# The compression step of a hybrid attention block: two taps of one group in the 128 rows, its input prepared earlier, its selection matmuls dropped

## The chip, the cores and the metric

One Trainium2 chip, one core of it. The metric is the device time of one execution in microseconds (us); lower is better. The kernel before takes 944.27 us (median of three runs, 944.01 to 944.28).

## The reference, cut to what matters

One layer (512 tokens, 1024 channels, float32): RMSNorm, one wide projection, three token mixers (A: softmax attention with a forget gate, "fox"; B: a short gated convolution; C: native sparse attention, "NSA"), a gated merge, then a gated feed-forward with a convolution and a last RMSNorm. The change touches the part of C that compresses keys and values. Two groups of 64 channels each are cut into 31 overlapping blocks of 32 tokens, one block every 16 tokens, and every block goes through a small MLP:

```
blk = groups(t)[:, :, cmp_idx]                      # (group, block, 32 taps, 64)
blk = (blk + pe).reshape(b, G, n_cmp, CMP_LEN * dh) # 2048 inputs per block
return jax.nn.gelu(blk @ w1) @ w2                   # w1 is 2048 x 64, w2 is 64 x 64
```

It is done once for keys (`b=0`) and once for values (`b=1`). The compressed keys then score against the queries with an ALiBi bias, which is where a table of distances (`alibi`) comes in; the same table serves the two other NSA branches.

## The kernel before, in words

Every engine has its own instruction list, and semaphores order them. All large products are done with weights split into a high and a low part: SP loads a 128x1024 weight tile (`raw`), ACT makes the high part (`w_hi`, L954 or L959), POOL the low part (`w_lo`, `split_lo`, L544), and PE runs a `project` (L634 to L636: 8 steps of 3 matmuls). Two slots are used in turn, so tile n is split while tile n-1 is multiplied. The order of the tiles is written out by hand.

The fox stage is a loop over four pairs of heads (`fox_pair`; the last one is written out as `fox_pair(PAIRS - 1, True)`). In one pair PE runs: projection n+1 (keys), projection n+2, the scores (L670), projections n+3, n+4, n+5, the transposes of the softmax (L690), projection n+6, and the product with the values (L709, L710). DVE follows it: `k_lo` (L1217, from projection n+1), then it waits for the scores, adds biases and takes maxima (L1235, the "masks"), writes `neg_mx` (L1333), on which ACT's exponentials wait (L968). ACT splits tile n+5 (L959) behind the first four exponentials, and POOL's `split_lo` of that tile waits for ACT. POOL's list in one pair is: splits n+1 and n+2, `f_diag` (L596), split n+3, four copies of values (`vp`, L606), splits n+4, n+5, n+6. Projection n+5 of the last pair yields `nk` number 3; `nk` number 0 and 1, the inputs of the compression, are written in pairs 0 and 1 (`nk_hi` by ACT, `nk_lo` by DVE).

Behind the last pair comes the compression:

- PE runs the projection of tile N_CMP+1, then waits for `cz_ready`. DVE, after its last work on pair 3 (L1364), fills `cz` (memsets L1376, sums `nk_hi + nk_lo` L1378, position columns L1382). `cz[:, b, r, :]` has the 128 channels of both groups in its rows and 66 columns: 32 half-blocks of group 0, 32 of group 1, two columns of position values; where a row and a column belong to different groups stands a zero.
- For each b, PE multiplies 16 times (r = 0 to 15) with `cz` as stationary and `w1` as moving operand (128 columns: first half of the taps, second half of the taps), into a bank of 66 rows (L795).
- DVE copies the bank to `hid_f` (L1390), and PE adds the two halves, shifted by one block, and the position part by multiplying with a selection matrix `sel` (L803). ACT applies GELU (L1074), between two loads of its function table (L1069, L1075).
- PE runs projection N_NSA, then the second layer of the MLP (L808, L813), projection N_NSA+1, and the scores of the first NSA branch (L670), which wait for `q_lo` (L1217) of DVE and for `cmp_lo`.
- POOL makes the distance table `alibi` with two iotas (L620) and one select (L623) only after it has waited for four semaphores, the last of them `cmp_done` (L813's); its split of tile N_NSA+2 stands behind that. DVE scales the table (L1400) behind its small work on the compression, and `q_lo` stands behind the scaling.

`cz`, `sel`, `hid_f` and `hid_k` lie where the softmax tile `p_f` lies, and `alibi` lies where tiles of the fox stage lie; so both are filled only once these are free.

Of the kernel before, what the change touches and what calls it, by code (L numbers as in the profile page):

```python
# [24 lines left out]
SEQ = 512  # L25
HEAD_DIM = 64
# [89 lines left out]
def hybrid_block(nc, x, norm_mix_g, w_in, b_in, cmp_pe_k, cmp_w1_k, cmp_w2_k, cmp_pe_v, cmp_w1_v,  # L116
# [13 lines left out]
    with ExitStack() as ctx:  # L130
        def sb(name, shape, dt=F, scope=ctx):
            return scope.enter_context(nc.sbuf_tensor(name, shape, dt))

        def sem(name):
            return ctx.enter_context(nc.semaphore(name))
# [44 lines left out]
        with ExitStack() as s:  # L180

            cz = sb("cz", [P128, 2, CMP_STRIDE, CZ_W], F, s)


            sel = sb("sel", [CZ_W, 2, 2 * N_BLK], F, s)
            hid_f = sb("hid_f", [CZ_W, 2, 2, HEAD_DIM], F, s)
            hid_k = sb("hid_k", [HEAD_DIM, 2 * N_BLK], F, s)
        with ExitStack() as s:  # L190
# [18 lines left out]
        kc_lo = sb("kc_lo", [P128, 2 * N_BLK], R, att)  # L209
        vc = sb("vc", [64, P128], R, att)  # L210

        with ExitStack() as s:
            fv_hi = sb("fv_hi", [P128, QT, BR_W], R, s)
            fv_lo = sb("fv_lo", [P128, QT, BR_W], R, s)
            vp = sb("vp", [P128, 2, QT, P128], R, s)
            k_hi = sb("k_hi", [P128, SEQ], R, s)
            k_lo = sb("k_lo", [P128, SEQ], R, s)
            f_bias = sb("f_bias", [P128, 2, SEQ], F, s)
            f_diag = sb("f_diag", [P128, 2, QT, P128], F, s)
            tri = sb("tri", [P128, P128], F, s)  # L220
            conv_b = sb("conv_b", [P128, SEQ], F, s)
            conv_c = sb("conv_c", [P128, SEQ], F, s)
            conv_t = sb("conv_t", [P128, SEQ + 2], F, s)
            conv_u = sb("conv_u", [P128, SEQ], F, s)
            lg_t = sb("lg_t", [P128, QT, V2_W - V2_V], F, s)
            vb = sb("vb", [P128, BR_W + V2_W], F, s)

            w1 = sb("w1", [P128, 2, CMP_STRIDE, 2, HEAD_DIM], F, s)
            w2k = sb("w2k", [HEAD_DIM, 2, P128], F, s)
            w2v = sb("w2v", [HEAD_DIM, HEAD_DIM], F, s)  # L230
            hid_v = sb("hid_v", [HEAD_DIM, 2, 2 * N_BLK], F, s)

        with ExitStack() as s:
            g_c = sb("g_c", [P128, KT, SEQ], F, s)
            mix = sb("mix", [P128, KT, SEQ], F, s)
            c_hi = sb("c_hi", [P128, PAIRS, SEQ], R, s)
            c_lo = sb("c_lo", [P128, PAIRS, SEQ], R, s)
            g_a = sb("g_a", [P128, SEQ], F, s)
            g_b = sb("g_b", [P128, SEQ], F, s)
            alibi = sb("alibi", [P128, 2, SEQ], F, s)  # L240


            o_s = sb("o_s", [P128, SEQ], F, s)
            o_t = sb("o_t", [P128, SEQ], F, s)
        att.close()
# [69 lines left out]
        pv_done = sem("pv_done")  # L315
        o_hi_done = sem("o_hi_done"); o_lo_done = sem("o_lo_done")
        o_saved = sem("o_saved"); o_sum = sem("o_sum"); o_mid = sem("o_mid")
        cz_ready = sem("cz_ready"); hid_done = sem("hid_done"); hid_ready = sem("hid_ready"); sel_ready = sem("sel_ready"); hid_sum = sem("hid_sum")
        gelu_done = sem("gelu_done")
        cmp_done = sem("cmp_done"); cmp_hi = sem("cmp_hi"); cmp_lo = sem("cmp_lo")  # L320
        c_scored = sem("c_scored"); c_step = sem("c_step"); c_exp = sem("c_exp")
# [37 lines left out]
        def _(sp):  # L359
# [93 lines left out]
            def fox_loads(i, last):  # L453
                n = N_FOX + 6 * i
                def load_w1(b):

                    for g in range(2):
                        for h in range(2):
                            sp.dma_start(w1[64 * g:64 * g + 64, b, ds(4 * i, 4), h, :],
                                         (cmp_w1_k, cmp_w1_v)[b][0].rearrange("(h r d) m -> h d r m", h=2, d=HEAD_DIM)[h, :, ds(4 * i, 4), :]) \  # L460
                                .then_inc(w1_loaded, 16)

                sp.wait_ge(masked, i + 1)
                sp.dma_start(f_bias[:, :, :], cum_dram[ds(2 * i, 2), :].rearrange("(o h) n -> o h n", o=1)
                             .to_broadcast([P128, 2, SEQ])).then_inc(fbias_loaded, 16)
                load8(n + 2, 1, w_k, O_CB + P128 * i)
                load8(n + 3, 0, w_k, O_CC + P128 * i)
                load_w1(0)
                load8(n + 4, 1, w_k, O_CX + P128 * i)
                load_w1(1)  # L470

                load8(n + 5, 0, w_k, O_KC + P128 * i + P128 * ((i + 1) // 4))
                if last:
                    load8(N_CMP, 1, w_k, O_GC + P128 * 4)
                    load8(N_CMP + 1, 0, w_k, O_GC + P128 * 5)
                else:
                    load8(n + 6, 1, w_k, O_FQ + P128 + P128 * i)
                    load8(n + 7, 0, w_k, O_FK + P128 + P128 * i)
# [62 lines left out]
        def _(pool):  # L541
# [70 lines left out]
            for n in range(N_CMP + 1, N_NSA + 2):  # L612
                split_lo(n % 2, n)

            pool.wait_ge(masked, PAIRS + 1)
            pool.wait_ge(pv_done, PAIRS + 1)
            pool.wait_ge(conv_lo, PAIRS + 1)
            pool.wait_ge(cmp_done, 2)
            for a in range(2):
                pool.iota(alibi[:, a, :], [[1, SEQ]], base=P128 - SEQ, channel_multiplier=-1,  # L620
                          allow_small_or_imprecise_dtypes=True).then_inc(alibi_ready, 1)
# [9 lines left out]
        def _(pe):  # L631
# [158 lines left out]
            project((N_CMP + 1) % 2, 1, N_CMP + 1, Z_CMP[1])  # L790
            pe.wait_ge(w1_loaded, 16 * (3 + 8 * PAIRS))
            for b in range(2):
                pe.wait_ge(cz_ready, 3 * b + 3)
                for r in range(CMP_STRIDE):
                    mm = pe.matmul(S[b][0:CZ_W, 0:P128], cz[:, b, r, :], w1[:, b, r, :, :].rearrange("p h m -> p (h m)"),  # L795
                                   start=(r == 0), stop=(r == CMP_STRIDE - 1))
                mm.then_inc(hid_done, 1)

            pe.wait_ge(sel_ready, 2)
            for b in range(2):  # L800
                pe.wait_ge(hid_ready, b + 1)
# [142 lines left out]
        def _(act):  # L944
# [124 lines left out]
            act.activation(act_cell[:, 1:2], eps_c[:, :], ACT.Gelu_apprx_tanh)  # L1069
            for b, dst in enumerate(([(hid_k[:, :], slice(0, 2 * N_BLK))],  # L1070
                                     [(hid_v[:, g, N_BLK * g:N_BLK * g + N_BLK], slice(N_BLK * g, N_BLK * g + N_BLK)) for g in range(2)])):
                act.wait_ge(hid_sum, b + 1)
                for d, cols in dst:
                    act.activation(d, S[2 + b][0:64, cols], ACT.Gelu_apprx_tanh).then_inc(gelu_done, 1)  # L1074
            act.activation(act_cell[:, 2:3], eps_c[:, :], ACT.Exp)  # L1075

            def nsa_q(i):
# [136 lines left out]
        def _(dve):  # L1214
# [101 lines left out]
            def fox_pair(i, last):  # L1316
                T = T_FOX + 6 * i
                dve.wait_ge(k_hi_done, i + 1)
                sub_lo(k_lo[:, :], Z[1][:, :], cols1[:, ds(C_FK + i, 1)], k_hi[:, :], z_free[1])

                dve.wait_ge(diag_ready, 2 * i + 2)
                dve.wait_ge(consts, N_CONST)
                for a, t in score_at:
# [48 lines left out]
            dve.wait_ge(pv_done, PAIRS + 1)
            dve.wait_ge(z_free[1], Z_CMP[1])
            for b, pe_col, pe_cols in ((0, C_PEK, cols1), (1, C_PEV, cols2)):
                for g in range(2):
                    dve.memset(cz[64 * g:64 * g + 64, b, :, N_BLK * (1 - g):N_BLK * (2 - g)], 0.0)  # L1376
                    rows = slice(64 * g, 64 * g + 64)
                    dve.tensor_tensor(cz[rows, b, :, N_BLK * g:N_BLK * g + N_BLK],  # L1378
                                      nk_hi[rows, b, :].bitcast(F).rearrange("p (c r) -> p r c", r=CMP_STRIDE),
                                      nk_lo[rows, b, :].bitcast(F).rearrange("p (c r) -> p r c", r=CMP_STRIDE), ALU.add) \  # L1380
                        .then_inc(cz_ready, 1)
                dve.tensor_copy(cz[:, b, :, 2 * N_BLK:CZ_W],  # L1382
                                pe_cols[:, pe_col:pe_col + CMP_LEN].rearrange("p (h r) -> p r h", h=2)).then_inc(cz_ready, 1)

            for h in range(2):
                dve.tensor_scalar(sel[:, h, :], ident[0:CZ_W, h:h + 2 * N_BLK], ident[0:CZ_W, 2 * N_BLK + h:2 * N_BLK + h + 1],
                                  None, ALU.add).then_inc(sel_ready, 1)
            for b in range(2):
                dve.wait_ge(hid_done, b + 1)
                dve.tensor_copy(hid_f[:, b, :, :], S[b][0:CZ_W, 0:P128].rearrange("p (h m) -> p h m", h=2)).then_inc(hid_ready, 1)  # L1390
            dve.wait_ge(cmp_hi, 1)
            dve.tensor_tensor(kc_lo[:, :], S[4][:, 0:2 * N_BLK], kc_hi[:, :].bitcast(F), ALU.subtract).then_inc(cmp_lo, 1)
            for a in range(2):
# [1 line left out]
                dve.wait_ge(cmp_hi, 2 + a)  # L1395
                dve.tensor_tensor(vc[rows, others], O[rows, cols], vc[rows, cols].bitcast(F), ALU.subtract).then_inc(cmp_lo, 1)

            dve.wait_ge(alibi_ready, 3)
            for a in range(2):
                dve.tensor_scalar(alibi[:, a, :], alibi[:, a, :], 0.5 ** (1 + 4 * a) / SCALE, None, ALU.mult).then_inc(alibi_scaled, 1)  # L1400
            dve.wait_ge(alibi_scaled, 2)

            with dve.Fori(0, PAIRS) as i:
# [211 lines left out]
```

## Time and profile before

| | |
|---|---|
| median of 3 runs | 944.27 us (944.01 to 944.28) |
| the profiled execution | 944.58 us, span of its instructions 942.9 us |
| PE busy (matmul) | 918.1 us, 97% of the span |
| DVE, ACT, POOL busy | 494.7, 372.9, 377.8 us |
| granted TensorE clock | 0.997 of full speed |

Times in the rows are microseconds from the start of the span. A busy PE means that matmuls are in flight. A row of the timeline gives the start, the time from start to end of the merged instructions, the engine, the line, the operation, the tiles written and read, and in brackets how long the engine was idle before it and what ended that.

### The profile page before, as it was taken

The page shows a single profiled execution, that of the slowest core. Times are in us where ns is not written, and L with a number is a line of the kernel's source. Part 1 is how long each engine was busy: PE and PEld are TensorE (multiplying, and loading weights), DVE is VectorE, ACT ScalarE, POOL GpSimd, SP SyncE. Part 2 cuts the span into 40 slices and gives each one's busy share as a digit, 9 for nine tenths or more (in the row PEclk, how much of TensorE's full clock was granted, in tenths as well). Part 3 has the DMA queues.
Part 4 walks back from the last instruction along what each step waited for, and adds up shares of the span by engine and source line. Part 5 has one row for each costly group of instructions (what it writes and reads, how often), then busy time and mean ns, then how long its engine had stood idle before and what let it go on. Part 6 is the DMA issues. An engine that isn't in the chain of part 4 may idle for free.

```text
span 942.9 us, 13884 instructions
## 1 busy us (share of the span) xinstructions
PE 918.1 (97%) x4488; PEld 760.1 (81%) x4488; DVE 494.7 (52%) x958; ACT 372.9 (40%) x646; POOL 377.8 (40%) x195
## 2 busy tenths in 40 slices
PE   6999999998999999999999999999999999999995
PEld 5888888887788888888887887888888888888884
DVE  4336464575555754656557576666666666200005
ACT  6445454353443543455443334333333333211123
POOL 4454454442323333323233444444444444444440
PEclk9999999999999999999999999999999999999998
DMA  6353334332122323213153323333333333222322
GB/s 183 94 153 103 101 106 110 98 88 67 46 68 67 86 51 88 67 44 89 45 178 90 90 88 91 89 89 105 95 89 108 92 89 109 92 89 89 103 97 90
DMA packets 149311, 87.56 MB, mean 93 GB/s; under 512 B 24719, under 2 KB 139805, under 8 KB 149285
## 3 DMA queue, kind: packets, MB, share of 16 engines
q1 hardware_dynamic: 149285, 87.23, 32.0%
q8 instruction: 15, 0.25, 0.1%
q14 instruction: 11, 0.09, 0.0%
HBM read 85.09 MB, written 2.11 MB: 92 GB/s over the span
## 4 chain that ended last, share of the span: by engine, by line
PE 59%; issue 30%; POOL 7%; DVE 2%; ACT 1%; DMA 1%; POOLq 0%; SPq 0%; DVEq 0%
PE z_bank L634 14%; PE z_bank L636 14%; PE z_bank L635 14%; POOL w_lo L544 7%; PE s_bank L636 4%; PE s_bank L634 3%; PE s_bank L635 3%; PE s_bank L690 1%; PE s_bank L670 1%; DMA x_in<-in_x 1%; PE o_bank L636 1%; PE o_bank L635 1%; PE o_bank L634 1%; DVE cz L1378 1%; PE s_bank L795 0%
## 5 line engine op out<-in xcount | busy, mean ns | idle before, releaser
L544 POOL TENSOR_TENSOR w_lo<-raw,w_hi 128x1024 fp32r<-128x1024 f32 (+1 forms) x145 | 355.2, 2450 | 529.9 <-ACT w_hi L959 434.1
L634 PE MATMUL z_bank<-h_hi,w_hi 128*128 128x512 f32 x768 | 302.4, 394 | 0.8 <-POOL w_lo L544 0.8
L636 PE MATMUL z_bank<-h_hi,w_lo 128*128 128x512 f32 x768 | 299.3, 390 | 0.0
L635 PE MATMUL z_bank<-h_lo,w_hi 128*128 128x512 f32 x768 | 299.0, 389 | 0.0
L959 ACT ACTIVATE w_hi<-raw 128x1024 fp32r<-128x1024 f32 x119 | 125.5, 1055 | 190.6 <-PE z_bank L636 190.5
L634 PEld LDWEIGHTS z_bank<-h_hi,w_hi 128*128 128x128 f32 x768 | 144.2, 188 | 32.5 <-POOL w_lo L544 2.2
L636 PEld LDWEIGHTS z_bank<-h_hi,w_lo 128*128 128x128 f32 x768 | 144.1, 188 | 30.6
L635 PEld LDWEIGHTS z_bank<-h_lo,w_hi 128*128 128x128 f32 x768 | 144.2, 188 | 29.1 <-issue 0.2
L1545 DVE SCALAR_TENSOR_TENSOR u_c<-u_t,cols,u_c 128x512 f32<-128x512 f32 x44 | 63.6, 1446 | 25.4 <-ACT u_c L1179 22.2
L968 ACT ACTIVATE p_f<-p_f,neg_mx 128x128 f32<-128x128 f32 (+1 forms) x96 | 52.6, 550 | 45.1 <-DVE neg_mx L1413 29.5
L1559 DVE TENSOR_TENSOR x<-s_bank,x 128x512 f32<-128x512 f32 x5 | 3.5, 692 | 114.1 <-PE s_bank L636 114.1
L1554 DVE TENSOR_TENSOR act_lo<-u_c,act_hi 128x512 f32 x22 | 42.0, 1907 | 20.0 <-ACT act_hi L1184 20.0
L634 PE MATMUL z_bank<-br_hi,w_hi 128*128 128x512 f32 x128 | 51.4, 401 | 0.0
L636 PE MATMUL z_bank<-br_hi,w_lo 128*128 128x512 f32 x128 | 50.6, 396 | 0.0
L635 PE MATMUL z_bank<-br_lo,w_hi 128*128 128x512 f32 x128 | 50.4, 394 | 0.0
L1235 DVE CUSTOM_DVE_ANT_0 p_f<-s_bank,alibi 128x384 f32<-128x384 f32 (+2 forms) x64 | 27.2, 485 | 42.5 <-PE s_bank L710 26.0
L636 PE MATMUL s_bank<-act_hi,w_lo 128*128 (+1 forms) x110 | 43.9, 399 | 0.0
L635 PE MATMUL s_bank<-act_lo,w_hi 128*128 (+1 forms) x110 | 43.4, 394 | 0.0
L634 PE MATMUL s_bank<-act_hi,w_hi 128*128 (+1 forms) x110 | 43.1, 392 | 0.0
L1181 ACT ACTIVATE u_c<-u_c 128x512 f32<-128x512 f32 x22 | 13.9, 632 | 70.8 <-DVE u_c L1545 70.8
L1226 DVE TENSOR_TENSOR pt_lo<-s_bank,pt_hi 128x512 fp32r<-128x512 f32 x60 | 36.9, 680 | 5.8 <-PE s_bank L690 5.8
L954 ACT ACTIVATE w_hi<-raw 128x1024 fp32r<-128x1024 f32 (+2 forms) x26 | 26.8, 1030 | 31.5 <-PE s_bank L636 17.6
(306 smaller groups left out, 1314.3 us busy)
## 6 DMA issues: line engine op xcount, KB each, us to landing
raw<-in_w_in SPq DMA_DIRECT2D x112, 256.0 KB, 3.2
raw<-in_w_up SPq DMA_DIRECT2D x88, 256.0 KB, 3.1
raw<-in_w_down SPq DMA_DIRECT2D x44, 256.0 KB, 2.9
raw<-in_w_o SPq DMA_DIRECT2D x16, 256.0 KB, 3.2
x_in<-in_x SPq DMA_DIRECT2D x4, 512.0 KB, 5.4
f_bias<-cum_scratch SPq DMA_DIRECT2D x4, 512.0 KB, 4.5
raw<-in_w_br_a SPq DMA_DIRECT2D x8, 256.0 KB, 3.1
raw<-in_w_br_b SPq DMA_DIRECT2D x8, 256.0 KB, 3.3
```

What stands on the lines that cost most here:

```text
L544: pool.tensor_tensor(w_lo[:, slot, 0:wide], raw[:, slot, 0:wide], w_hi[:, slot, 0:wide].bitcast(F), ALU.subtract) \
L634: pe.matmul(out, w[0], r[0], start=first, stop=False)
L635: pe.matmul(out, w[0], r[1], start=False, stop=False)
L636: return pe.matmul(out, w[1], r[0], start=False, stop=last)
L954: act.activation(w_hi[:, slot, 0:wide], raw[:, slot, 0:wide], ACT.Copy).then_inc(hi_split, 1)
L959: act.activation(w_hi[:, slot, :], raw[:, slot, :], ACT.Copy).then_inc(hi_split, 1)
L968: act.activation(t, t, ACT.Exp, bias=neg_mx[:, a, i:i + 1], accum_out=p_sum[:, a, i:i + 1]).then_inc(exp_done, 1)
L1181: act.activation(u_c[:, :], u_c[:, :], ACT.Silu).then_inc(u_silu, 1)
L1226: dve.tensor_tensor(dst, src, hi.bitcast(F), ALU.subtract).then_inc(pt_lo_done, 1)
L1235: return dve.tensor_tensor_reduce(p_f[:, a, P_OFF[i] + k0:P_OFF[i] + k1], S[bank][:, col + k0:col + k1], bias, SCALE, -3e38, ALU.add, ALU. ...
L1545: dve.scalar_tensor_tensor(u_c[:, :], u_t[:, tap:SEQ + tap], cols2[:, ds(C_FFN + FT * tap + i, 1)], u_c[:, :], ALU.mult, ALU.add).then_inc ...
L1554: dve.tensor_tensor(act_lo[:, i, :], u_c[:, :], act_hi[:, i, :].bitcast(F), ALU.subtract).then_inc(act_lo_done, 1)
```

## The change

Three things are changed together.

1. The layout of the product. `cz` holds two taps of one group in its 128 rows (rows 0 to 63 tap r, rows 64 to 127 tap r+8), so there are no zeros, and 8 steps do for 16. `w1` holds each weight once instead of twice. `w1` becomes the stationary operand (128 columns), `cz` the moving one (66 columns); the result is 128x66 in banks 1 and 2. The two halves are added by DVE (`hid_s`, `hid_t`, `hid_b`), and the position part goes in as ACT's bias. The selection matrix, its matmuls and `hid_f` are gone.
2. `cz` has its own memory. DVE fills it in the last fox pair, between `k_lo` and the masks: for each b, two times (sum of group 0, sum of group 1, copy of positions).
3. `alibi` has its own memory. POOL makes it right behind the split of tile N_NSA+1 without the four waits; DVE scales it ahead of the copies `hid_s` instead of behind the compression.

```diff
-            pool.wait_ge(masked, PAIRS + 1)
-            pool.wait_ge(pv_done, PAIRS + 1)
-            pool.wait_ge(conv_lo, PAIRS + 1)
-            pool.wait_ge(cmp_done, 2)
             for a in range(2):
                 pool.iota(alibi[:, a, :], [[1, SEQ]], base=P128 - SEQ, channel_multiplier=-1,
...
-                pe.wait_ge(cz_ready, 3 * b + 3)
-                for r in range(CMP_STRIDE):
-                    mm = pe.matmul(S[b][0:CZ_W, 0:P128], cz[:, b, r, :], w1[:, b, r, :, :].rearrange("p h m -> p (h m)"),
-                                   start=(r == 0), stop=(r == CMP_STRIDE - 1))
+                pe.wait_ge(cz_ready, 6 * b + 6)
+                for r in range(HALF_R):
+                    mm = pe.matmul(S[1 + b][:, 0:CZ_W], w1[:, b, r, :, :].rearrange("p h m -> p (h m)"), cz[:, b, r, :],
+                                   start=(r == 0), stop=(r == HALF_R - 1))
                 mm.then_inc(hid_done, 1)
-
-            pe.wait_ge(sel_ready, 2)
-            for b in range(2):
-                pe.wait_ge(hid_ready, b + 1)
-                for h in range(2):
-                    mm = pe.matmul(S[2 + b][0:64, 0:2 * N_BLK], hid_f[:, b, h, :], sel[:, h, :], start=(h == 0), stop=(h == 1))
-                mm.then_inc(hid_sum, 1)
...
-                act.wait_ge(hid_sum, b + 1)
+                act.wait_ge(hid_sum, 2 * b + 2)
                 for d, cols in dst:
-                    act.activation(d, S[2 + b][0:64, cols], ACT.Gelu_apprx_tanh).then_inc(gelu_done, 1)
+                    act.activation(d, hid_t[:, b, cols], ACT.Gelu_apprx_tanh, bias=hid_b[:, b:b + 1]).then_inc(gelu_done, 1)
...
+                if last:
+                    dve.wait_ge(z_free[1], Z_FOX[1] + 3 * i + 1)
+                    for b, pe_col, pe_cols in ((0, C_PEK, cols1), (1, C_PEV, cols2)):
+                        for s in range(2):
+                            to = slice(64 * s, 64 * s + 64)
+                            for g in range(2):
+                                rows = slice(64 * g, 64 * g + 64)
+                                hi, lo = (t[rows, b, :].bitcast(F).rearrange("p (c s r) -> p s r c", s=2, r=HALF_R)[:, s, :, :] for t in (nk_hi, nk_lo))
+                                dve.tensor_tensor(cz[to, b, :, N_BLK * g:N_BLK * g + N_BLK], hi, lo, ALU.add).then_inc(cz_ready, 1)
+                            dve.tensor_copy(cz[to, b, :, 2 * N_BLK:CZ_W],
+                                            pe_cols[0:64, pe_col:pe_col + CMP_LEN].rearrange("p (h s r) -> p s r h", h=2, s=2)[:, s, :, :]) \
+                                .then_inc(cz_ready, 1)
...
+            dve.wait_ge(alibi_ready, 3)
+            for a in range(2):
+                dve.tensor_scalar(alibi[:, a, :], alibi[:, a, :], 0.5 ** (1 + 4 * a) / SCALE, None, ALU.mult).then_inc(alibi_scaled, 1)
             for b in range(2):
                 dve.wait_ge(hid_done, b + 1)
-                dve.tensor_copy(hid_f[:, b, :, :], S[b][0:CZ_W, 0:P128].rearrange("p (h m) -> p h m", h=2)).then_inc(hid_ready, 1)
+                dve.tensor_copy(hid_s[:, b, :], S[1 + b][64:P128, 0:CZ_W]).then_inc(hid_ready, 1)
+            for b in range(2):
+                dve.wait_ge(hid_ready, b + 1)
+                dve.tensor_tensor(hid_t[:, b, :], S[1 + b][0:64, 0:2 * N_BLK], hid_s[:, b, 1:2 * N_BLK + 1], ALU.add).then_inc(hid_sum, 1)
+                dve.tensor_tensor(hid_b[:, b:b + 1], S[1 + b][0:64, 2 * N_BLK:2 * N_BLK + 1], hid_s[:, b, 2 * N_BLK + 1:CZ_W], ALU.add).then_inc(hid_sum, 1)
```

The old filling of `cz` and `sel` behind the last pair (L1372 to L1387) and the old scaling (L1398 to L1400) are gone. The loads of `w1` stay four per b and pair, each of half the size.

## Rows read from the trace of the kernel before

**Rows 1.** The page: busy time, share of the span and instructions of each engine.

```profile
PE 918.1 (97%) x4488; PEld 760.1 (81%) x4488; DVE 494.7 (52%) x958; ACT 372.9 (40%) x646; POOL 377.8 (40%) x195
```

**Rows 2.** Timeline of PE from the last projection before the compression to the NSA scores.

```profile
222.47 0.39 PE L636 MATMUL z_bank<-h_hi,w_lo 128*128 128x512 f32 x1
224.71 3.68 PE L795 MATMUL s_bank<-w,cz 128*66 128x128 f32 x32 [1.85 <-DVE cz L1382]
229.33 3.71 PE L795 MATMUL s_bank<-w,cz 128*66 128x128 f32 x32 [0.94 <-DVE cz L1382]
232.97 0.89 PE L803 MATMUL s_bank<-sel,hid_f 66*64 66x64 f32 x8
233.80 0.50 PE L634 MATMUL z_bank<-h_hi,w_hi 128*128 128x512 f32 x1
...
239.46 0.63 PE L808 MATMUL s_bank<-hid_k,w2k 64*128 64x32 f32 x4
...
240.39 0.50 PE L634 MATMUL z_bank<-h_hi,w_hi 128*128 128x512 f32 x1
...
245.74 0.39 PE L636 MATMUL z_bank<-h_hi,w_lo 128*128 128x512 f32 x1
247.05 0.51 PE L670 MATMUL s_bank<-nk_hi,q_hi 64*128 64x256 f32 x2 [0.92 <-DVE q_lo L1217]
```

**Rows 3.** Timeline of PE, the transposes of pair 3: stationary and moving 128 columns.

```profile
207.03 2.34 PE L690 MATMUL s_bank<-ident,p_f 128*128 128x128 f32 x20
```

**Rows 4.** The tile cz (duration min/median/max in ns); DVE and POOL at its last sum.

```profile
L1378 DVE TENSOR_TENSOR cz<-nk_hi,nk_lo x4: 911/1066/2477, 221.6 to 226.6; 64x512 f32<-64x512 f32 x4
226.59 2.48 DVE L1378 TENSOR_TENSOR cz<-nk_hi,nk_lo 64x512 f32<-64x512 f32 x1
224.61 3.54 POOL L544 TENSOR_TENSOR w_lo<-raw,w_hi 128x1024 fp32r<-128x1024 f32 x1 [5.55 <-ACT w_hi L954]
```

**Rows 5.** Timeline of POOL in pair 3: splits n+3, n+4, n+5 and the value copies.

```profile
184.75 2.39 POOL L544 TENSOR_TENSOR w_lo<-raw,w_hi 128x1024 fp32r<-128x1024 f32 x1 [3.01 <-ACT w_hi L959]
187.09 0.74 POOL L606 CAST vp<-fv_hi 128x256 fp32r x2
...
190.25 2.41 POOL L544 TENSOR_TENSOR w_lo<-raw,w_hi 128x1024 fp32r<-128x1024 f32 x1 [1.73 <-ACT w_hi L959]
197.54 2.40 POOL L544 TENSOR_TENSOR w_lo<-raw,w_hi 128x1024 fp32r<-128x1024 f32 x1 [4.88 <-ACT w_hi L959]
```

**Rows 6.** ACT, POOL and DVE around the compression: table loads, distance table, q_lo.

```profile
225.84 0.20 ACT L1069 ACTIVATE act_cell<-eps_c 128x1 f32<-128x1 f32 x1
234.19 1.28 ACT L1075 ACT_TABLE_LOAD   x1
240.62 1.08 POOL L620 IOTA alibi<- 128x512 f32 x2 [12.48 <-PE o_bank L813]
241.86 1.06 POOL L623 TENSOR_SCALAR_AFFINE_SELECT alibi<-alibi 128x1024 f32<-128x1024 f32 x1
242.96 2.96 DVE L1400 TENSOR_SCALAR alibi<-alibi 128x512 f32<-128x512 f32 x2 [1.01 <-POOL alibi L623]
246.24 0.75 DVE L1217 SCALAR_TENSOR_TENSOR q_lo<-z_bank,cols,q_hi 128x512 fp32r<-128x512 f32 x1 [0.33 <-DVE alibi L1400]
```

**Rows 7.** Timeline of DVE in pair 3, between k_lo and the masks.

```profile
183.76 0.75 DVE L1217 SCALAR_TENSOR_TENSOR k_lo<-z_bank,cols,k_hi 128x512 fp32r<-128x512 f32 x1 [2.55 <-ACT k_hi L962]
189.86 0.06 DVE L1244 MEMSET wait_cell<- 128x1 f32 x1 [5.36 <-PE s_bank L670]
```

**Rows 8.** DVE and POOL where both want SBUF operands, in a later stage.

```profile
559.71 0.68 DVE L1527 TENSOR_TENSOR x_sq<-x 128x512 f32<-128x512 f32 x1
560.43 2.77 DVE L1530 TENSOR_TENSOR x_acc<-x_acc,x_sq 128x512 f32<-128x512 f32 x1
559.97 2.68 POOL L544 TENSOR_TENSOR w_lo<-raw,w_hi 128x1024 fp32r<-128x1024 f32 x1 [3.35 <-ACT w_hi L954]
```

**Rows 9.** Timeline of PE: first matmul of projection n+5 in pair 3.

```profile
201.58 0.39 PE L634 MATMUL z_bank<-h_hi,w_hi 128*128 128x512 f32 x1
```

More of the change, by code:

```diff
@@ L105 @@
 CZ_W = 2 * N_BLK + 2
+HALF_R = CMP_STRIDE // 2
 P_LEN = [P128 * (i + 1) for i in range(QT)]
@@ L180, in hybrid_block @@
         with ExitStack() as s:
[L184 to L190, printed above, removed]
             p_f = sb("p_f", [P128, 2, P_ALL], F, s)
@@ L210, in hybrid_block @@
         vc = sb("vc", [64, P128], R, att)
+        cz = sb("cz", [P128, 2, HALF_R, CZ_W], F, att)
+        hid_s = sb("hid_s", [HEAD_DIM, 2, CZ_W], F, att)
+        hid_t = sb("hid_t", [HEAD_DIM, 2, 2 * N_BLK], F, att)
+        hid_b = sb("hid_b", [HEAD_DIM, 2], F, att)
+        hid_k = sb("hid_k", [HEAD_DIM, 2 * N_BLK], F, att)
+        alibi = sb("alibi", [P128, 2, SEQ], F, att)
         with ExitStack() as s:
@@ L226, in hybrid_block @@
             vb = sb("vb", [P128, BR_W + V2_W], F, s)
-            w1 = sb("w1", [P128, 2, CMP_STRIDE, 2, HEAD_DIM], F, s)
+            w1 = sb("w1", [P128, 2, HALF_R, 2, HEAD_DIM], F, s)
             w2k = sb("w2k", [HEAD_DIM, 2, P128], F, s)
@@ L239, in hybrid_block @@
             g_b = sb("g_b", [P128, SEQ], F, s)
-            alibi = sb("alibi", [P128, 2, SEQ], F, s)
             o_s = sb("o_s", [P128, SEQ], F, s)
@@ L317, in hybrid_block @@
         o_saved = sem("o_saved"); o_sum = sem("o_sum"); o_mid = sem("o_mid")
-        cz_ready = sem("cz_ready"); hid_done = sem("hid_done"); hid_ready = sem("hid_ready"); sel_ready = sem("sel_ready"); hid_sum = sem("hid_sum")
+        cz_ready = sem("cz_ready"); hid_done = sem("hid_done"); hid_ready = sem("hid_ready"); hid_sum = sem("hid_sum")
         gelu_done = sem("gelu_done")
@@ L455, in load_w1 @@
                 def load_w1(b):
-                    for g in range(2):
+                    for s in range(2):
                         for h in range(2):
-                            sp.dma_start(w1[64 * g:64 * g + 64, b, ds(4 * i, 4), h, :],
-                                         (cmp_w1_k, cmp_w1_v)[b][0].rearrange("(h r d) m -> h d r m", h=2, d=HEAD_DIM)[h, :, ds(4 * i, 4), :]) \
-                                .then_inc(w1_loaded, 16)
+                            sp.dma_start(w1[64 * s:64 * s + 64, b, ds(2 * i, 2), h, :],
+                                         (cmp_w1_k, cmp_w1_v)[b][0].rearrange("(h s r d) m -> h s d r m", h=2, s=2, d=HEAD_DIM)
+                                         [h, s, :, ds(2 * i, 2), :]).then_inc(w1_loaded, 16)
                 sp.wait_ge(masked, i + 1)
@@ L1319, in fox_pair @@
                 sub_lo(k_lo[:, :], Z[1][:, :], cols1[:, ds(C_FK + i, 1)], k_hi[:, :], z_free[1])
+                if last:
+                    dve.wait_ge(z_free[1], Z_FOX[1] + 3 * i + 1)
+                    for b, pe_col, pe_cols in ((0, C_PEK, cols1), (1, C_PEV, cols2)):
+                        for s in range(2):
+                            to = slice(64 * s, 64 * s + 64)
[6 more added lines that the diff above has]
+                                .then_inc(cz_ready, 1)
                 dve.wait_ge(diag_ready, 2 * i + 2)
@@ L1370, in _ @@
             fox_pair(PAIRS - 1, True)
[L1372 to L1387, printed above, removed]
+            dve.wait_ge(alibi_ready, 3)
+            for a in range(2):
+                dve.tensor_scalar(alibi[:, a, :], alibi[:, a, :], 0.5 ** (1 + 4 * a) / SCALE, None, ALU.mult).then_inc(alibi_scaled, 1)
             for b in range(2):
                 dve.wait_ge(hid_done, b + 1)
-                dve.tensor_copy(hid_f[:, b, :, :], S[b][0:CZ_W, 0:P128].rearrange("p (h m) -> p h m", h=2)).then_inc(hid_ready, 1)
+                dve.tensor_copy(hid_s[:, b, :], S[1 + b][64:P128, 0:CZ_W]).then_inc(hid_ready, 1)
[3 more added lines that the diff above has]
+                dve.tensor_tensor(hid_b[:, b:b + 1], S[1 + b][0:64, 2 * N_BLK:2 * N_BLK + 1], hid_s[:, b, 2 * N_BLK + 1:CZ_W], ALU.add).then_inc(hid_sum, 1)
             dve.wait_ge(cmp_hi, 1)
@@ L1396, in _ @@
                 dve.tensor_tensor(vc[rows, others], O[rows, cols], vc[rows, cols].bitcast(F), ALU.subtract).then_inc(cmp_lo, 1)
-            dve.wait_ge(alibi_ready, 3)
-            for a in range(2):
-                dve.tensor_scalar(alibi[:, a, :], alibi[:, a, :], 0.5 ** (1 + 4 * a) / SCALE, None, ALU.mult).then_inc(alibi_scaled, 1)
             dve.wait_ge(alibi_scaled, 2)
```

## The prediction, made before the changed kernel was run

> **What bounds the kernel now.** I read the page first, for which engine fills the span. PE is busy for 918.1 of 942.9 us [rows 1], so a change pays if it takes matmul time off PE or closes one of its few gaps, and costs if it opens a new one. Next I read PE's own timeline around the compression, since that is where the edit is. The reader should look there at the starts and at the brackets [rows 2]. The last projection's last matmul starts at 222.47, the next projection at 233.80. In these 11.33 us lie two waits for `cz` (1.85 and 0.94 us), two groups of 16 matmuls (3.68 and 3.71 us) and the selection (0.89 us). Then a projection and the small matmuls to 240.39, another projection, and one more wait, 0.92 us, for `q_lo` before the scores at 247.05. Third, I read DVE and POOL in the last fox pair, where the filling of `cz` goes, and followed from the masks which PE step waits for them.
>
> **Product and waits (gain).** The trace shows each of the 16 matmuls as two records, 32 in all. Their pace is (3.68 - 0.27)/31 = 0.11 us, with 66 stationary and 128 moving columns. After the change 8 matmuls per b are 16 records, with 128 stationary and 66 moving columns. That shape is nowhere in the trace. Nearest are the transposes with 128 and 128, at (2.34 - 0.27)/19 = 0.109 us [rows 3], and the second layer with 128 stationary and 32 moving columns, (0.63 - 0.27)/3 = 0.12 us for a record [rows 2]. So fewer moving columns don't make a record shorter when 128 are stationary. I take 0.111; the bounds are 0.055 (time halves with the moving columns: another 1.8 us of gain) and 0.12 (0.3 us less). 32 records in one run make 3.55 us. Before them, by the step from projection to small matmuls (last matmul at 239.14 by the 0.227 us pace, small ones at 239.46), 0.32 us; behind them 0.2. The next projection starts at 222.47 + 0.32 + 3.55 + 0.1 = 226.45, not at 233.80: 7.35 us earlier. Both waits for `cz` are gone in it, since `cz` is ready some 25 us before, and so is the selection, because PE now goes straight to projection N_NSA.
>
> **What must come in time behind it.** The second layer would now start at 226.45 + 5.66 = 232.11 [rows 2], and needs both GELUs. ACT is through with the first table load at 226.0, since its work follows the end of the projection at 222.9, as before. POOL's split of tile N_NSA+1 starts at 224.61 and lasted 3.54 us only because DVE's sum of `cz` was in its way [rows 4]; alone it is 2.40 [rows 5]. So iotas and select [rows 6] run from 227.05 to 229.4, and DVE scales the table by 230.2: two operations of 0.42, with no POOL work beside them (the 2.96 us in [rows 6] is one that waited for a split). Copies, sums and bias sums are six small DVE operations of 0.15 to 0.25 us, so the first GELU can start at 231.0 and the last ends at 231.7. Slack at PE: 0.4 to 1 us. Cost nothing; if that cover is gone, each us of lateness is a us.
> ACT then loads the exponential's table, 1.28 us, and only then makes `q_hi`: at 233.2, 1 us later than projection N_NSA would allow. Behind it come a split of 1.05, `kc_hi`, `vc`, then DVE's three small subtractions, and `q_lo` ends at 236.5. The scores need it at 245.74 + 0.32 - 7.35 = 238.7. So the 0.92 us wait for `q_lo`, whose cause is that DVE scaled `alibi` late and against POOL [rows 6], goes: scores at 238.7 instead of 247.05, **8.3 us** in all. POOL's split of tile N_NSA+2 moves from 242.9 to about 235; its load and SP's next ones move ahead with it. `w1` loads of half the size are in no wait of PE's. I put them at zero, 0.3 us either way.
>
> **The filling of cz in the last pair (cost).** Looks free: DVE is idle from 184.51 to the masks at 189.86 [rows 7]. The eight sums are 64x256 each. The four old ones, 64x512, took 0.91 to 1.10 alone [rows 4]; with 0.16 of fixed time in 1.03, half the elements make 0.60, and 0.53 from start to start. Alone: 0.6 + 7 x 0.53 + four copies of 0.1 = 4.7 us, so done at 189.3. But POOL works in the same stretch: split n+3 from 184.75, four value copies until 188.5, split n+4 from 190.25 [rows 5]. And DVE operations with both operands in SBUF do not run beside a POOL operation: in [rows 8] the sum that starts at 560.43, while a split holds on, takes 2.77 us instead of 0.68; the split itself, issued at 559.97, ends at 562.65, that is 2.26 us after the DVE operation in front (ends 560.39) let go. The last sum of `cz` did the same, 2.48 us, ending 0.92 behind the split [rows 4]. So each waits for the other's current instruction, and then it is its turn.
> The Trainium skill (page "SBUF — State Buffer", section "Who interferes with whom") states this rule, and it speaks against the change: a DVE instruction with two SBUF inputs contends with a GpSimd instruction that reads SBUF, and whoever is first holds the pair for the whole instruction. By it the four value copies block too, for which this trace has no row; with the copies left out the sum below would be 1.2 us less.
> From 184.57 on DVE and POOL take turns. DVE: 0.60 + 7 x 0.48 (0.92 less half of the elements, [rows 4]) + 0.1 = 4.1 us. POOL: 2.26 for split n+3, four copies at 0.30 (0.74 for two, less the overlap), and, since only five or six sums are done by 190.25, split n+4 as well, 2.26: 5.7 us. DVE is done at 184.57 + 4.1 + 5.7 = 194.4, and the masks start 4.5 us late. Bounds: 0 (no blocking, 189.3) and 6 us (gaps of 0.16 behind every sum as well).
> What waits for the masks: `neg_mx`, ACT's first four exponentials, then ACT's split of tile n+5, then POOL's, 197.54 to 199.94 [rows 5]. PE starts projection n+5 at 201.58 [rows 9]. Slack 1.64, less 0.08 for the semaphore: 1.56 us. A stall of 4.5 - 1.56 = **2.9 us** comes, at projection n+5. Later steps have more slack: the transposes are at 207.03 [rows 3] + 2.9, while DVE's second normalisation would end near 206.2; tile n+6 is split by 208 for 212. So no second stall. Bounds of the stall: 0 and 4.4.
>
> **Sum.** 8.3 - 2.9 = 5.4 us less. In the profiled execution's terms 944.58 - 5.4 = 939.2, on a span of 937.5; that execution was 0.3 above the median of 944.27, so for the median 938.9. The rest of the kernel is PE at work without gaps, so it moves earlier as it is.
>
> **Rivals.**
> 1. *No blocking in the last pair* (DVE keeps its place, or sums are faster). Masks within 1.5 us of their old time, no stall at n+5: 944.3 - 8.3 = 936.0. For it: 4.7 us of work in 5.36 us of idle time. Against it: [rows 8] and the 2.48 in [rows 4].
> 2. *The GELU chain becomes the bound as well.* `alibi` now stands ahead of `hid_s` on DVE, and 0.4 us of slack is little. If POOL's iotas come 2 us later (its split held up), PE waits about 1.5 us at L808, on top of the 2.9: 940.4. For it: five engine changes in a row, and a new 1 us delay of `q_hi`. Against it: POOL has nothing else between 227.0 and 233.
> 3. *Slower than before:* DVE in pair 3 so late that the stall at n+5 eats all. Price: a us per us beyond 1.56; it decides from 8.3 + 1.56 = 9.9 us of lateness of the masks. For that each of the twelve operations would have to lose some 0.8 us to POOL. At 12 us late: 944.3 - 8.3 + 10.4 = 946.4. Against it: POOL has only 5.7 us of work to put in the way.
> 4. *The product isn't shorter* (128x66 records at 0.22, load and stream one after the other): 3.55 more, 942.4. Against it: [rows 3].
>
> **Chances and range.** Forecast, a stall of 1.5 to 4 us at n+5 and the rest as reckoned (937.5 to 940): 0.62. Rival 1: 0.17. Rival 2: 0.10. Rival 4: 0.03. Rival 3: 0.04; the remaining 0.04 is for what moves less than 0.2% (1.9 us, about what a measurement of this kernel can tell from no change) for a cause that I don't see. Range 935.8 to 940.8: from rival 1 to the worst stall of 4.4 us (940.4) and most of rival 2. Faster 0.92, same 0.04, slower 0.04.
>
> **What would show it.** Right: no idle time ahead of the 32 records of the product; about 3.6 us for them; projection N_NSA about 4 us behind the last matmul of the one before; no wait for `q_lo` ahead of the scores; one new wait of PE for `w_lo` at projection n+5 of pair 3, 2 to 4 us; sums of `cz` with a median near 0.6 us and two or more with over 2 us; masks at 193 to 195. Wrong: masks at 190 and no wait there (then 936); a wait of PE at L808 (then the GELU chain is late); records of the product at 0.055 or 0.2 us.

## The result, and the profile after

The changed kernel takes 940.72 us (median of 8 runs, 939.89 to 942.48) against 944.27 (8 runs): ratio 0.9964, 95% interval [0.9955, 0.9974]. By the ratio that is 3.4 us less, where 5.4 were forecast; the interval lets it be 2.5 to 4.2. The forecast range (935.8 to 940.8) was too narrow at its upper end: the median lies just inside it, and the time by the ratio, 944.27 x 0.9964 = 940.9, just outside.

The profiled execution took 940.64 us, with a span of 938.9. PE's timeline over the edited stretch answers [rows 2], [rows 3] and [rows 9]. The columns are those of the rows before; the three matmuls of a `project` are now L629 to L631.

```profile
200.74 0.39 PE L631 MATMUL z_bank<-h_hi,w_lo 128*128 128x512 f32 x1
204.56 0.79 PE L629 MATMUL z_bank<-h_hi,w_hi 128*128 128x512 f32 x1 [3.44 <-POOL w_lo L543]
205.15 0.63 PE L630 MATMUL z_bank<-h_lo,w_hi 128*128 128x512 f32 x1
205.58 0.63 PE L631 MATMUL z_bank<-h_hi,w_lo 128*128 128x512 f32 x1
...
211.65 2.35 PE L685 MATMUL s_bank<-ident,p_f 128*128 128x128 f32 x20
...
227.09 0.39 PE L631 MATMUL z_bank<-h_hi,w_lo 128*128 128x512 f32 x1
227.32 3.68 PE L790 MATMUL s_bank<-cz,w 128*128 128x66 f32 x32
230.81 0.48 PE L629 MATMUL z_bank<-h_hi,w_hi 128*128 128x512 f32 x1
...
236.46 0.63 PE L796 MATMUL s_bank<-hid_k,w2k 64*128 64x32 f32 x4
...
242.73 0.39 PE L631 MATMUL z_bank<-h_hi,w_lo 128*128 128x512 f32 x1
243.05 0.51 PE L665 MATMUL s_bank<-nk_hi,q_hi 64*128 64x256 f32 x2
```

The gains are all there. From the last matmul before the compression to the next projection it is 230.81 - 227.09 = 3.72 us, where it was 11.33: 7.61 less. From there to the scores it is 12.24, where it was 13.25: 1.01 less, and no bracket stands at 243.05. The loss is in the first four rows. Projection n+5 would have followed at 200.97 (0.227 us behind the last matmul); it starts at 204.56, 3.59 us late. Then its matmuls start 0.43 us apart instead of 0.227, and from its start to the transposes it takes 7.09 us instead of 5.45, another 1.64. The table of stretches (its length, then the busy us and instructions of PE, weight loads, DVE, ACT and POOL, then the granted clock, the DMA share and GB/s) says what kind of slowness that is:

```profile
204.50:211.65 7.15, 7.09 (x24) 5.67 (x25) 6.14 (x10) 2.01 (x4) 2.39 (x2) 0.77 0.59 141
211.65:227.30 15.65, 15.65 (x85) 13.57 (x84) 9.67 (x13) 7.41 (x12) 4.81 (x2) 1.00 0.26 71
```

A mean clock of 0.77 in a stretch that starts slow and ends at the normal pace: 1.2 GHz first, 2.4 GHz later. The account of the two spans closes: -0.61 (this execution was ahead by that already at `k_lo`, 183.15 against 183.76), +3.59, +1.64, -7.61, -1.01 = -4.00 = 938.9 - 942.9. Without the 0.61, which stems from before the edited stretch, that is 3.39 us less, the measured 3.4.

Where the 3.59 come from, on DVE and POOL (answering [rows 7] and [rows 5]):

```profile
183.15 0.75 DVE L1205 SCALAR_TENSOR_TENSOR k_lo<-z_bank,cols,k_hi 128x512 fp32r<-128x512 f32 x1 [2.56 <-ACT k_hi L950]
183.93 3.35 DVE L1317 TENSOR_TENSOR cz<-nk_hi,nk_lo 64x256 f32<-64x256 f32 x2
187.31 0.27 DVE L1318 COPY cz<-cols 64x16 f32<-64x16 f32 x1
187.62 1.51 DVE L1317 TENSOR_TENSOR cz<-nk_hi,nk_lo 64x256 f32<-64x256 f32 x2
189.16 0.27 DVE L1318 COPY cz<-cols 64x16 f32<-64x16 f32 x1
189.46 3.33 DVE L1317 TENSOR_TENSOR cz<-nk_hi,nk_lo 64x256 f32<-64x256 f32 x2
...
194.53 0.29 DVE L1223 CUSTOM_DVE_ANT_0 p_f<-s_bank,f_diag 128x128 f32<-128x128 f32 x1
184.13 2.67 POOL L543 TENSOR_TENSOR w_lo<-raw,w_hi 128x1024 fp32r<-128x1024 f32 x1 [3.00 <-ACT w_hi L947]
186.76 1.14 POOL L605 CAST vp<-fv_hi 128x256 fp32r x2
187.85 1.55 POOL L605 CAST vp<-fv_lo 128x256 fp32r x2
189.64 2.69 POOL L543 TENSOR_TENSOR w_lo<-raw,w_hi 128x1024 fp32r<-128x1024 f32 x1 [0.24 <-ACT w_hi L947]
```

DVE and POOL take turns: two pairs of sums last 3.35 and 3.33 us instead of 1.27, each with a whole split of POOL inside; POOL's splits and copies are longer by 0.3 to 0.8. The masks start at 194.53, 5.28 us after their old place (189.86 - 0.61).

### The profile page after: what moved, and what is told of

Read it like the earlier page. It is cut to its first block, busy times and chain, and to the rows that moved or that the text cites. A ratio compares the mean times of both kernels' runs of the same rounds, so it can differ in the third digit from the quotient of the medians.

```text
span 938.9 us, 13804 instructions
## 1 busy us (share of the span) xinstructions
PE 914.4 (97%) x4448; PEld 756.3 (81%) x4448; DVE 495.2 (53%) x962; ACT 373.2 (40%) x646; POOL 378.1 (40%) x195
## 4 chain that ended last, share of the span: by engine, by line
issue 42%; PE 41%; POOL 13%; ACT 2%; DVE 1%; DMA 1%; POOLq 0%; SPq 0%; DVEq 0%
POOL w_lo L543 11%; PE z_bank L629 10%; PE z_bank L631 10%; PE z_bank L630 10%; PE s_bank L631 3%; PE s_bank L630 3%; PE s_bank L629 3%; POOL f_diag L595 1%; POOL vp L605 1%; PE o_bank L631 1%; DMA x_in<-in_x 1%; PE o_bank L630 1%; PE o_bank L629 1%; ACT w_hi L942 0%; DVE y_out L1573 0%
## 5 line engine op out<-in xcount | busy, mean ns | idle before, releaser
L629 PE MATMUL z_bank<-h_hi,w_hi 128*128 128x512 f32 x768 | 303.3, 395 | 4.3 <-POOL w_lo L543 4.3
L631 PE MATMUL z_bank<-h_hi,w_lo 128*128 128x512 f32 x768 | 299.7, 390 | 0.0
L629 PEld LDWEIGHTS z_bank<-h_hi,w_hi 128*128 128x128 f32 x768 | 144.6, 188 | 36.6 <-POOL w_lo L543 6.0
L631 PEld LDWEIGHTS z_bank<-h_hi,w_lo 128*128 128x128 f32 x768 | 144.5, 188 | 30.5
L629 PE MATMUL z_bank<-br_hi,w_hi 128*128 128x512 f32 x128 | 51.4, 401 | 0.0
L631 PE MATMUL z_bank<-br_hi,w_lo 128*128 128x512 f32 x128 | 50.6, 395 | 0.0
L631 PE MATMUL s_bank<-act_hi,w_lo 128*128 (+1 forms) x110 | 43.9, 399 | 0.0
L629 PE MATMUL s_bank<-act_hi,w_hi 128*128 (+1 forms) x110 | 43.1, 392 | 0.0
```

Of the source, the lines that this page charges most:

```text
L629: pe.matmul(out, w[0], r[0], start=first, stop=False)
L631: return pe.matmul(out, w[1], r[0], start=False, stop=last)
```

## The experiments

The theory: the early filling makes the masks late because DVE and POOL take turns; that makes PE wait at n+5, and behind the wait its clock is at half speed. Rivals: the loss comes from elsewhere in the change; DVE simply has too much to do; the slow matmuls lack data. Each run was timed beside the kernel before on the same chip (944.15 to 944.19 us there).

**e1: the same work in two other places.** The filling in two halves, where DVE is idle and POOL mostly too.

```diff
                 dve.tensor_scalar(neg_mx[:, :, :], mx[:, :, :], -1.0, None, ALU.mult).then_inc(neg_ready, 1)
+                if last:
+                    fill_cz(0)
...
                 pt_low(i)
+                if last:
+                    fill_cz(1)
```

> The changed kernel with the same filling of cz cut in two: b=0 behind neg_mx of the last fox pair, b=1 behind its last pt_lo. In both places DVE was idle for 2.4 and 3.2 us and POOL has no work for most of it. Theory (the early filling delays the masks because sums and POOL take turns; that stalls PE at projection n+5, and the stall brings the clock down): no wait of PE at n+5, clock at full speed throughout, masks at 189 to 190, and all 8.6 us of the gain stay: 935.7 us, ratio 0.991. Rival (the loss comes from elsewhere: from the new memory places, from the product, from the alibi order): near 940.7, as the changed kernel.

Measured: 936.15 us, ratio 0.9912 [0.9897, 0.9927]; span 934.2 with the clock at 0.997. This is the fastest version here: 8.0 us below the kernel before, 4.6 below the change. DVE's timeline in the two places, and PE's at the product:

```profile
193.98 1.27 DVE L1311 TENSOR_TENSOR cz<-nk_hi,nk_lo 64x256 f32<-64x256 f32 x2
195.28 0.17 DVE L1312 COPY cz<-cols 64x16 f32<-64x16 f32 x1
...
216.19 3.36 DVE L1311 TENSOR_TENSOR cz<-nk_hi,nk_lo 64x256 f32<-64x256 f32 x2
...
222.58 3.68 PE L790 MATMUL s_bank<-cz,w 128*128 128x66 f32 x32
```

In the first place two sums take 1.27 us. In the second one sum still waits out a split of POOL (3.36 for two), and it costs nothing, since PE comes to `cz` only at 222.58 and doesn't wait. So the same twelve operations cost nothing or about 5 us by where they stand.

**e2 and e5: the same place and count, with operands from PSUM.** First only the second operand of the sums, then the small copies too. e2 leaves out the low part of `nk`, e5 the position values as well, so only their times count.

```diff
+                                lo = O[rows, :].rearrange("p (c s r) -> p s r c", s=2, r=HALF_R)[:, s, :, :]
                                 dve.tensor_tensor(cz[to, b, :, N_BLK * g:N_BLK * g + N_BLK], hi, lo, ALU.add).then_inc(cz_ready, 1)
```

> The changed kernel with the second operand of the eight sums of cz read from a PSUM bank instead of nk_lo, in the same place, with the same count and shape; what is left out is the low part of nk in the compression's input. Theory (two SBUF operands contend with POOL): the sums take 0.6 us each and none takes over 1 us, POOL's split n+3 and the value copies take their 2.40 and 0.37 us again, masks at 189 to 190, no wait of PE at n+5: 935.7 us, ratio 0.991. Rival (eight sums and four copies are simply too much DVE work for the gap, or the strided reads are slow by themselves): masks at 193 or later, 939 to 941.

> As e2_psum_operand, and the four copies of position values (64x16) read from the same PSUM bank as well; left out: the low part of nk and the position values. In e2 the sums ran freely (1.2 us for two), but two of the four copies took 1.3 and 1.4 us, each until POOL's split was through, and PE still waited 1.1 us. Theory (every DVE operation that reads only SBUF here waits for POOL, a 16-element copy too): all twelve operations run freely, the filling is done by 189.6 to 190, masks at most 0.5 us late, no wait of PE at n+5, time 935.8 to 936.3. Rival (the copies are late for a reason of their own, such as waiting for the sums' writes): copies of over 1 us again and 937.3, as e2.

Measured: e2 937.31 us, 0.9923 [0.9908, 0.9939]; e5 936.21 us, 0.9910 [0.9895, 0.9925]. The tile `cz` in the changed kernel, in e2 and in e5 (duration min/median/max in ns, first and last start in us), for e2 also PE at projection n+5:

```profile
L1317 DVE TENSOR_TENSOR cz<-nk_hi,nk_lo x8: 592/678/2708, 183.9 to 193.7; 64x256 f32<-64x256 f32 x8
L1318 DVE COPY cz<-cols x4: 167/219/271, 187.3 to 194.3; 64x16 f32<-64x16 f32 x4
```
```profile
L1318 DVE TENSOR_TENSOR cz<-nk_hi,o_bank x8: 581/596/610, 184.5 to 190.7; 64x256 f32<-64x256 f32 x8
L1319 DVE COPY cz<-cols x4: 169/736/1386, 185.8 to 191.4; 64x16 f32<-64x16 f32 x4
202.86 0.50 PE L629 MATMUL z_bank<-h_hi,w_hi 128*128 128x512 f32 x1 [1.15 <-POOL w_lo L543]
```
```profile
L1318 DVE TENSOR_TENSOR cz<-nk_hi,o_bank x8: 587/590/608, 185.3 to 190.3; 64x256 f32<-64x256 f32 x8
L1319 DVE COPY cz<-o_bank x4: 168/168/169, 186.6 to 190.9; 64x16 f32<-64x16 f32 x4
```

With one operand in PSUM no sum takes over 0.61 us, in the middle of POOL's work, and POOL's split n+3 is back at 2.39. So it isn't the number or the stride of the operations. My expectation for e2 missed one thing: two of the copies, of 16 elements a row from SBUF to SBUF, now took 1.39 and 1.30 us, because they met POOL's splits; PE still waited 1.15 us. With these read from PSUM as well (e5) the whole filling took 5.8 us, the wait at n+5 was gone, and the time is that of e1.

**e3 and e4: the wait kept, PE kept at work in it.** PE's last pair is written out in both; e3 has 15 spare matmuls ahead of projection n+5.

```diff
+                for _ in range(warm):
+                    pe.matmul(O[:, :], h_hi[:, 0, 0:P128], h_hi[:, 0, :], start=True, stop=True)
                 project(0, 1, n + 5, Z_FOX[1] + z + 2)
```

> The changed kernel with PE's last fox pair written out and 15 spare matmuls (128x512, about 0.227 us each, 3.4 us) put into bank O just ahead of projection n+5 of that pair, where PE otherwise waits 3.6 us for w_lo. Theory (the drop of the granted clock to half behind the wait is caused by the idle PE, and costs 1.64 us on its own): clock 1.00 in the whole stretch, projection n+5 takes 5.45 us instead of 7.09, time 940.7 - 1.6 = 939.1, ratio 0.9945. Rival (the clock falls for another reason, or the slow matmuls are slow for want of operands): 940.7 or later.

> Control for e3_warm: the changed kernel with PE's last fox pair written out in the same way and no spare matmuls. Both theories: nothing changes, 940.7 us, ratio 0.9964, stall of 3.6 us at n+5 and a clock at half speed behind it. If this one is faster by itself, the difference of e3_warm to it counts, not that to the changed kernel.

Measured: e3 939.28 us (938.72 to 939.72), 0.9948 [0.9934, 0.9962]; e4 940.66 us (939.59 to 942.26), 0.9964 [0.9951, 0.9978]. The medians are 1.4 us apart, and e3's five times are closer together. The intervals overlap, so the pair alone doesn't carry it. In e3 the spare matmuls fill the wait, and the projection behind them takes 209.79 - 204.22 = 5.57 us instead of 7.09:

```profile
200.45 3.56 PE L777 MATMUL o_bank<-h_hi 128*128 128x512 f32 x15
204.22 0.47 PE L629 MATMUL z_bank<-h_hi,w_hi 128*128 128x512 f32 x1 [0.21 <-POOL w_lo L543]
...
209.79 2.34 PE L685 MATMUL s_bank<-ident,p_f 128*128 128x128 f32 x20
```

But e4's profiled execution, its fastest, did not lose its clock behind the same wait, against my expectation:

```profile
205.13 0.47 PE L629 MATMUL z_bank<-h_hi,w_hi 128*128 128x512 f32 x1 [3.52 <-POOL w_lo L543]
205.10:210.90 5.80, 5.77 (x27) 4.78 (x28) 4.83 (x9) 1.91 (x5) 2.39 (x1) 1.00 0.48 120
```

So a wait of 3.5 us can bring the clock down and need not. Two more pairs were made to see this larger.

**e6 and e9: a shorter wait.** Nine of the twelve operations stay early (e6); e9 adds 8 spare matmuls in the wait.

```diff
+                    fill_cz(0)
+                    fill_cz(1, (0,))
                 dve.wait_ge(diag_ready, 2 * i + 2)
...
                 pt_low(i)
+                if last:
+                    fill_cz(1, (1,))
```

> The changed kernel with nine of the twelve filling operations (six sums, three copies) left ahead of the masks and the last three put behind the last pt_lo. Theory: POOL's split n+4 still comes in between, so masks start 3.8 us late instead of 5.3, and by the slack of 1.56 us PE waits 2.2 us at n+5. Time 936.1 + 2.2 = 938.3 if the clock holds, 939.9 if it falls as behind the wait of 3.6 us. Rival (the wait isn't set by the masks' lateness one to one): a wait of 3.6 us or none.

> e6_six_early with PE's last fox pair written out and 8 spare matmuls (1.8 us) in its wait of 2.0 us at n+5. e6's profiled execution kept its clock and took 937.99, but the median of its five was 940.37, at lower mean clocks (0.992 to 0.995). Theory (in most executions even the 2 us wait is followed by half speed, and that is what the median pays): all executions at 0.996 or 0.997, median 938.0 to 938.5, ratio 0.9937. Rival (the median's extra 2.4 us have another source, and the spare matmuls change nothing): 940.4.

Measured: e6 940.37 us (937.99 to 941.38), 0.9962 [0.9948, 0.9976]; e9 937.91 us (937.28 to 938.61), 0.9933 [0.9919, 0.9947]. PE at n+5 in e6 and in e9:

```profile
203.11 0.50 PE L629 MATMUL z_bank<-h_hi,w_hi 128*128 128x512 f32 x1 [1.84 <-POOL w_lo L543]
```
```profile
201.95 1.97 PE L777 MATMUL o_bank<-h_hi 128*128 128x512 f32 x8
204.09 0.47 PE L629 MATMUL z_bank<-h_hi,w_hi 128*128 128x512 f32 x1 [0.17 <-POOL w_lo L543]
```

e6's profiled execution was its fastest, with a wait of 1.84 us and the clock kept (1.00 in the 6 us behind it); it is 2 us from e1, near what was reckoned. But the other four took 940.26 to 941.38, at mean clocks of 0.992 to 0.995, and with the spare matmuls all five are at 938.61 or below; the two intervals do not overlap (0.9948 against 0.9947). (e9 also has PE's last pair written out, which alone changed nothing in e4. One of e9's five executions has a mean clock of 0.995 and not 0.996 or 0.997; its half speed lies 17 us into the span, at the start of PE's work, and not here.) So in most executions even this wait cost about 2.5 us on top of its own 2, and spare matmuls took that away. That it was half speed behind the wait is inferred: the slower executions of e6 have no trace, and a mean clock does not say where it fell (one execution of e1 has 0.994 too, at 936.38 us).

**e7 and e10: the filling where it was before.** All twelve operations behind the last pair; e10 adds 4 and 15 spare matmuls in the two waits for `cz`.

```diff
             fox_pair(PAIRS - 1, True)
 
+            fill_cz(0)
+            fill_cz(1)
             dve.wait_ge(alibi_ready, 3)
```

> The changed kernel with the whole filling of cz behind the last fox pair, where the kernel before had it; new product, no selection, early alibi. It tells what the new product gives by itself. Theory: no wait at n+5; PE waits for cz about 0.7 us ahead of b=0 and about 3 us ahead of b=1, since POOL's split of N_NSA+1 comes between the sums; next projection about 7.5 us behind the last one instead of 11.3; with the q_lo wait gone 4.8 us of gain, 939.4 (up to 941 if the clock falls behind the 3 us). Rival (the early filling itself is worth little, the product and the selection nearly all): 937 or less.

> e7_fill_late with spare matmuls in its two waits for cz: 4 (0.9 us) ahead of b=0, 15 (3.4 us) ahead of b=1. In e7 the second product took 3.55 us instead of 1.8 and the projection behind it 7.5 instead of 5.45, at half speed. Theory (the clock falls because PE idles 3.7 us, and that alone turns a gain of about 4 us into none): clock 0.997, product and projection at their normal times, 944.8 - 3.9 = 940.9, ratio 0.9964. Rival (they are slow for want of data or banks): 944.8.

Measured: e7 944.76 us, 1.0004 [0.9995, 1.0013]: no gain at all, outside what I had expected. e10 940.65 us, 0.9965 [0.9952, 0.9977]: about 4 us less (4.1 by the medians, 3.7 by the ratios, since the two ran on different chips), by adding work. e7's timeline of PE and two stretches, the second product and the projection behind it:

```profile
224.67 1.97 PE L790 MATMUL s_bank<-cz,w 128*128 128x66 f32 x16 [1.14 <-DVE cz L1312]
230.34 3.68 PE L790 MATMUL s_bank<-cz,w 128*128 128x66 f32 x16 [3.70 <-DVE cz L1312]
233.77 0.77 PE L629 MATMUL z_bank<-h_hi,w_hi 128*128 128x512 f32 x1
...
241.61 0.63 PE L796 MATMUL s_bank<-hid_k,w2k 64*128 64x32 f32 x4
230.30:233.70 3.40, 3.36 (x16) 3.36 (x16) 0.99 (x3) 0.00 (x0) 0.00 (x0) 0.50 0.32 95
233.70:241.60 7.90, 7.90 (x26) 6.10 (x25) 0.70 (x5) 2.26 (x5) 0.00 (x0) 0.70 0.00 0
```

And e10's:

```profile
224.34 3.69 PE L789 MATMUL s_bank<-h_hi 128*128 128x512 f32 x15
228.39 2.00 PE L792 MATMUL s_bank<-cz,w 128*128 128x66 f32 x16 [0.35 <-DVE cz L1314]
230.19 0.48 PE L629 MATMUL z_bank<-h_hi,w_hi 128*128 128x512 f32 x1
...
235.86 0.63 PE L798 MATMUL s_bank<-hid_k,w2k 64*128 64x32 f32 x4
```

The same 16 records take 3.68 us at clock 0.50 and 2.00 with the wait filled, with the same data and banks. That settles the rival of missing data. The waits in e7 are longer than I reckoned (1.14 and 3.70, not 0.7 and 3) because a copy of 16 elements a row took 2.21 us beside POOL's split. The low clock ate the rest: 1.68 us in the product and, from the start of the projection to the second layer, 7.84 us instead of 5.67, another 2.17. The gain of 8.62 less the waits (1.14 and 3.70) and less these 3.85 leaves nothing. The kernel before had waits in this place too, 1.85 and 0.94 us with a long product between them [rows 2], and kept its clock (1.00 from 222.47 to 233.80). So with `cz` filled late the rest of the change was worth nothing as it stood, and 3.3 us by the ratio once the waits were filled.

**e8: the distance table as before, on top of e1.** POOL makes it only behind `cmp_done`, and DVE's scaling goes back behind its small work on the compression.

> e1_spread with the distance table as in the kernel before: POOL makes it behind cmp_done, DVE scales it behind the small work on the compression. Theory (the 0.92 us wait for q_lo before the first NSA scores came from that order): the wait is back, 0.9 to 1.1 us, and the time is 937.1 instead of 936.15. Rival (the wait went only because everything ahead of it became shorter): 936.2, no wait.

```diff
+            pool.wait_ge(cmp_done, 2)
             for a in range(2):
                 pool.iota(alibi[:, a, :], [[1, SEQ]], base=P128 - SEQ, channel_multiplier=-1,
```

Measured: 936.53 us, 0.9918 [0.9905, 0.9932], 0.4 above e1; the intervals can't tell the two apart. The profile can: the wait before the first NSA scores is back (0.82 us), behind DVE's scaling that again lasts 2.94 us beside a split:

```profile
234.92 2.94 DVE L1395 TENSOR_SCALAR alibi<-alibi 128x512 f32<-128x512 f32 x2 [0.92 <-POOL alibi L619]
239.00 0.51 PE L666 MATMUL s_bank<-nk_hi,q_hi 64*128 64x256 f32 x2 [0.82 <-DVE q_lo L1206]
```

## Why the prediction was right or wrong

- **Product and waits: right.** Reckoned 7.35 us, measured 7.61. (The prediction names 0.2 us behind the product and adds 0.1; with 0.2 it would have been 7.25.) A record's pace is (3.68 - 0.27)/31 = 0.11, as taken from the row with 128 stationary columns.
- **The chain behind it: right, with little to spare.** `hid_k` was made at 235.38 and the second layer started at 236.46, the wait for `q_lo` went (1.01 us). Together 8.6 us gained, where 8.3 were forecast.
- **The stall at n+5: right in place and cause, 0.7 us too small.** Forecast 2.9, measured 3.59. The masks were 5.3 us late and not 4.5: the filling took 10.6 us where I had 9.8, since I put three of the four copies at nothing (the four took 0.17 to 0.27 each); the slack of 1.56 was near (5.28 - 3.59 = 1.69).
- **The failed step: the price of that stall.** I took each us of waiting to cost one us. The wait brought PE to half speed in the profiled execution, 1.64 us on top, so the stall cost 3.59 + 1.64 = 5.23 and not 2.9. The gain of 8.62 less 5.23 is the 3.4 that was measured. e3, e9 and e10 show such an extra by taking it away: 1.4, 2.5 and about 4 us less with spare matmuls in the wait than e4, e6 and e7. The granted clock was 0.997 over the kernel before, and I never asked what the new wait would do to it. The term that was mis-sized is the loss: 5.2 for 2.9; and its upper bound, 4.4, was too low by the same omission, so the range ended at 940.8.
- **The rule on the shared port.** The Trainium skill (page "SBUF — State Buffer", section "Who interferes with whom") gave that POOL's value copies block too. The trace agrees: pairs of 1.14 and 1.55 us for 0.74 and 0.75. The same section counts `copy` and `tensor_scalar` among the operations that can contend, when their operands meet the conditions of a 2-port mode. e2, e7 and e10 show it for copies of 16 elements a row (1.30 to 2.25 us), e8 for the scaling of the distance table (2.94 us for 0.76), and I had not weighed it for the copies.
- **The rivals.** "No blocking" (936.0) is what e1 and e5 reach by other means: 936.15 and 936.21. The GELU chain didn't become a bound. The mechanism of "slower than before" didn't occur in the change, but in e7 a wait of 3.7 us with the clock behind it undid a whole gain.

## What to carry to other kernels

An idle stretch of DVE was free here only where POOL was idle too: before moving DVE work into a gap, look at what POOL does in the same microseconds, also for the smallest SBUF copies, or take one operand from PSUM. And a new wait of PE is priced with its clock: in this kernel waits of 2 to 4 us cost between once and about twice their length. To tell, compare with a run in which spare matmuls fill the wait. Filling it cost 0.1 to 0.2 us at most: projection n+5 starts 3.77 us late in e3, and 3.59 and 3.68 us late in the change and in e4.

## What the runs showed of the hardware that I had not expected

- PE's clock after a short wait. Behind 3.44 us of waiting seven to eight matmuls ran at half pace in one execution; behind 3.52 us none in another (e4). Behind 3.70 us the second product (3.68 us for 2.00) and half of a projection did. The Trainium skill (page "TensorE: Matmul & The Clock Gate", section "What's actually happening") has the gate set by how busy PE was of late; the slow rows agree. e4's row, at full speed behind a wait as long, shows that the length of the wait alone does not decide it. Why one execution keeps its clock and another doesn't is open: only one execution of each kernel has a trace, and for e6's slower ones only the mean clock is known.
- A DVE copy of 64x16 elements from SBUF to SBUF took 0.17 us alone and 1.30 to 2.25 us where a split of POOL was under way (e2, e7, e10). Read from PSUM it took 0.17 beside the same splits (e5).
- DVE sums of 64x256 with a stride of 16 elements took 0.59 us with one operand in PSUM (e5) and 0.62 with both in SBUF where POOL was idle (e1).
